# Rotation sums to GpSimd, one modulation to ScalarE, and another order of turns, norms and filler

### What is the reference?

```python
def apply_rope(x, cos, sin):
    x1, x2 = jnp.split(x, 2, axis=-1)
    return jnp.concatenate([x1 * cos - x2 * sin, x2 * cos + x1 * sin], axis=-1)

sh_m, sc_m, gt_m, sh_f, sc_f, gt_f = adaln(c, w_ada, b_ada)     # silu(c) @ w_ada + b_ada, in six
h_x = rms_norm(x, g_norm_mix) * (1 + sc_m) + sh_m               # "modulate"
q, k, v, f, gates = split_in_proj(h_x @ w_in)                   # 16 query heads, 4 key/value heads of 64
q = apply_rope(rms_norm(q, g_q), cos, sin)
k = apply_rope(rms_norm(k, g_k), cos, sin)
attn = blocked_attention(q, concat(k_ctx, k), concat(v_ctx, v)) # softmax over 2304 keys
four = fourier_mix(f)                                           # Re(DFT2) in 4 channel groups
mix = (g_attn * (attn @ w_attn_proj) + g_four * (four @ w_fourier_proj)) @ w_o
x = x + gt_m * mix
x = x + gt_f * swiglu(modulate(rms_norm(x, g_norm_ffn)), w_gate_up, w_down)
return rms_norm(x, g_final)
```

### What was edited?

GpSimd makes the sums of the rotation for all key pairs and for query groups 0 to 3 (`k_add`, `q_add`); VectorE made them. ScalarE modulates block 1 in place of GpSimd, with a semaphore of its own. TensorE transposes query groups 0 and 1 ahead of the third key pair. ScalarE's norms of x tiles 12 to 17 come earlier, the last of them ahead of the first exponential. In the plan, the late adaLN pieces stand further apart at the start, the query groups from 16 on are laid out a little later among the mixing items, and a fold stays off the edges of a unit.

```diff
@@ plan()
-            longs += [("q", 4), f[0], ("q", 5), f[1], f[2], late.pop(0), f[3], late.pop(0)]
+            longs += [("q", 4), f[0], ("q", 5), f[1], f[2], late.pop(0), f[3]]
...
-    longs += [("q", 12), ("q", 13)]
+    longs += [("q", 12), late.pop(0), ("q", 13)]
...
-        for _ in range((2 if L % 2 == 0 else 1) if nq < 28 else 1):
+        for _ in range((2 if L % 3 == 0 or L == 1 else 1) if nq < 28 else 1):
...
-                    shorts += [(b + 6 + a, "ch", fg * 4 + a) for a in range(4)]
-                    shorts += [(b + 10, "gx", fg), (b + 12, "px", fg)]
+                    at = b + 2
+                    while not 2 <= at % UB <= UB - 3:
+                        at += 1
+                    end["fold", fg] = at
+                    shorts += [(at + 4 + a, "ch", fg * 4 + a) for a in range(4)]
+                    shorts += [(at + 8, "gx", fg), (at + 10, "px", fg)]
@@ TensorE
             if i < 2:
                 q_mm(2 * i, 2 * i, 0, 1)
                 q_mm(2 * i + 1, 2 * i + 1, 0, 1)
+            if i == 1:
+                turn_q(0, 0)
+                turn_q(1, 1)
         turn_k(0)
-        for i in range(4):
-            turn_q(i, i)
+        turn_q(2, 2)
+        turn_q(3, 3)
@@ ScalarE
+        w.wait_ge(s["modp"], 5)
+        hT_done(w, NFIRST - 1)
+        for k in range(8):
+            v = hT[:, 1, k, :]
+            ins = h.activation(out=v, in_=v, func=AF.Identity, scale=mcol(0)[:, k:k + 1], bias=mcol(1)[:, k:k + 1])
+        ins.then_inc(s["moda"], 1)
         square_k(0)
...
         values(1)
+        norms_x(NFIRST // 2)
         rstd_k(1)
+        square_q(2, 2, hsq_f[0])
         rstd_q(1)
-        square_q(2, 2, hsq_f[0])
         square_q(3, 3, hsq_f[1])
+        turned_q(0, 0)
         rstd_q(2)
-        norms_x(NFIRST // 2)
+        turned_q(1, 1)
         square_k(2)
         values(2)
+        norms_x(NFIRST // 2 + 1)
         rstd_q(3)
         rstd_k(2)
         turned_k(0)
-        for i in range(4):
-            turned_q(i, i)
-        norms_x(NFIRST // 2 + 1)
+        turned_q(2, 2)
+        norms_x(NKP - 1)
+        turned_q(3, 3)
...
-            if b == 0:
-                norms_x(NKP - 1)
@@ VectorE: k_add(i) gone from the setup and the six first steps, and the sum from first_rotate(i)
...
@@ GpSimd
+        def k_add(i):
+            j = i % 2
+            w.wait_ge(s["hw"], i + 1)
+            h.tensor_tensor(out=halves(hu_k[j]), in0=halves(hu_k[j]), in1=swapped(hw_k[j]), op=ALU.add).then_inc(s["had"], 1)
+
+        def q_add(i):
+            j = i % 2
+            w.wait_ge(s["qhw"], i + 1)
+            h.tensor_tensor(out=halves(hu_f[j]), in0=halves(hu_f[j]), in1=swapped(hw_f[j]), op=ALU.add).then_inc(s["qad"], 1)
...
-        modulate(hT[:, 1, :, :], 0)
         modulate(hT[:, 2, :, :], 0)
+        k_add(0)
+        q_add(0)
+        q_add(1)
         load_k(Wq[1], wq_d[1], r["d_wq"][1], 8)
         load_k(Wf, wf_d, s["d_wf"], 8)
+        k_add(1)
+        q_add(2)
+        q_add(3)
+        k_add(2)
+        k_add(3)
         hT_done(w, 13)
         modulate(hT[:, 3, :, 0:256], 0)
+        k_add(4)
         hT_done(w, 15)
         modulate(hT[:, 3, :, 256:512], 0)
+        k_add(5)
         hT_done(w, 17)
         modulate(hcT, 1)
+        for i in (6, 7, 8):
+            k_add(i)
```

More of the change, by code:

```diff
@@ L38 @@
 SEMS = """const scond scbc tabk tabq ac acd modp sq ln rs xn xT hTe hTd mod kps vps ve qps hsq hw hred had hr hrT hrTe
- hqT hrTq kln krs qsq qhw qred qad qhr qln qra qrs modg fps fe fs ff ch che gx gxe pq pqe pp ppd px pxd ar arh ard
+ hqT hrTq kln krs qsq qhw qred qad qhr qln qra qrs moda modg fps fe fs ff ch che gx gxe pq pqe pp ppd px pxd ar arh ard
  qk exp av ave rp turn attn m0 m1 m2 m3 t0 t2 d1 d3 mt
@@ L466, in keys_values @@
                     w.wait_ge(s["mod"], 1)
+                elif i < 4:
+                    w.wait_ge(s["moda"], 1)
                 else:
-                    w.wait_ge(s["modg"], 1 if i < 4 else 2 if i < 6 else i - 3)
+                    w.wait_ge(s["modg"], 1 if i < 6 else i - 4)
                 w.wait_ge(s["d_wkv"], 16)
@@ L1016, in k_heads @@
             h.tensor_reduce(out=st(c0, 8), in_=heads(hsq_k[j]), axis=AX.X, op=ALU.add).then_inc(s["hred"], 1)
[L1018 to L1021, removed]
         def k_scale(i):
@@ L1055, in first_rotate @@
         def first_rotate(i):
-            q_rotate(i, hu_f[i % 2], hw_f[i % 2])
+            w.wait_ge(s["qad"], i + 1)
+            w.wait_ge(s["qrs"], i + 1)
+            if i >= 2:
+                w.wait_ge(s["hqT"], i - 1)
+            tt(heads(hr_q[i % 2]), heads(hu_f[i % 2]), per_head(st(32 + (i % 2) * 16, 8)), ALU.mult).then_inc(s["qhr"], 1)
         h.memset(mhalf, -0.5).then_inc(s["const"], 1)
@@ L1097, in vector @@
         k_heads(0)
-        k_add(0)
         first_heads(0)
@@ L1103, in vector @@
         k_heads(1)
-        k_add(1)
         first_rotate(1)
@@ L1110, in vector @@
         k_heads(2)
-        k_add(2)
         first_rotate(3)
@@ L1224, in read_values @@
                sums.unsqueeze(3).to_broadcast([128, 2, 4, 64]), ALU.mult).then_inc(s["ave"], 1)
-        folds = {END["f", 4 * fg + 3] + 2 + piece: (fg, piece) for fg in range(4) for piece in range(3)}
+        folds = {END["fold", fg] + piece: (fg, piece) for fg in range(4) for piece in range(3)}
         tables = {NJOIN + 1: 1, END["q", 7] + 10: 2, END["q", 15] + 10: 3}
@@ L1231, in vector @@
                 k_scale(b + NPRE - 1)
-                k_add(b + NPRE)
                 if b < 3:
```

### What did one profiled run look like?

The page is one execution under the profiler, slowest core; times in us unless marked ns, Lnnn a source line. Parts: engine busy times, 40 slices in busy tenths (PEclk is TensorE's granted clock), DMA queues, the critical chain, the costliest instruction groups (busy, mean ns, idle before and its releaser), DMA issues.

```text
span 1411.3 us, 28188 instructions; the slowest of 8 cores (1402.2 to 1411.3 us)
## 1 busy us (share of the span) xinstructions
PE 1303.4 (92%) x10768; PEld 648.0 (46%) x10768; DVE 516.4 (37%) x867; ACT 788.2 (56%) x980; POOL 155.3 (11%) x227
## 2 busy tenths in 40 slices
PE   2278989999999999999999997999999999999997
PEld 2246444444444444444444443554444444444443
DVE  3366354555234433322111232763112211124443
ACT  4057767888999989999999831672111111111111
POOL 1124111111011201100000000220000000000000
PEclk9989999999999999999999998999999999999999
DMA  9950343311412112322342378672416312023231
GB/s 238 192 115 19 57 85 61 83 39 35 80 28 53 18 38 54 54 46 45 70 80 54 63 137 190 166 233 65 90 31 119 75 30 53 8 75 120 105 120 60
DMA packets 24180, 115.86 MB, mean 82 GB/s; under 512 B 3569, under 2 KB 3698, under 8 KB 20082
## 3 DMA queue, kind: packets, MB, share of 16 engines
q0 software_dynamic: 9072, 65.54, 26.0%
q1 hardware_dynamic: 14978, 48.52, 10.2%
HBM read 162.81 MB, written 16.78 MB: 127 GB/s over the span
## 4 chain that ended last, share of the span: by engine, by line
PE 78%; DMA 8%; DVE 5%; ACT 4%; issue 3%; SPq 1%; POOL 0%; DVEq 0%; ACTq 0%; POOLq 0%
PE PS L437 44%; PE PS L523 11%; PE PS L779 11%; PE PS L539 10%; DMA SB<-w_ada 3%; DVE SB L967 3%; ACT SB L918 3%; DMA x_scratch<-SB 2%; DMA SB<-w_mix 1%; DMA SB<-x 1%; PE PS L537 1%; PE PS L642 1%; PE PS L506 0%; DVE SB L978 0%; ACT SB L824 0%
## 5 line engine op out<-in xcount | busy, mean ns | idle before, releaser
L437 PE MATMUL PS<-SB 128*128 128x512 bf16 (+1 forms) x3328 | 749.4, 374 | 19.6 <-DMA SB<-w_mix 8.6
L918 ACT ACTIVATE SB<-PS 128x1024 bf16<-128x1024 f32 x576 | 562.7, 1024 | 82.2 <-PE PS L523 74.8
L437 PEld LDWEIGHTS PS<-SB 128*128 128x128 bf16 x3328 | 304.3, 99 | 381.2 <-issue 90.9
L967 DVE TENSOR_TENSOR SB<-PS,SB 128x512 f32<-128x512 f32 (+3 forms) x294 | 194.4, 676 | 417.4 <-PE PS L437 253.4
L523 PE MATMUL PS<-SB 64*128 64x512 bf16 x1152 | 225.4, 390 | 8.1 <-ACT SB L918 5.4
L539 PE MATMUL PS<-SB 128*128 128x65 bf16 x4608 | 190.1, 194 | 0.0
L957 ACT ACTIVATE SB<-PS 128x512 f32<-128x512 f32 x88 | 52.4, 597 | 241.2 <-PE PS L437 240.1
L539 PEld LDWEIGHTS PS<-SB 128*128 128x128 bf16 x4608 | 162.1, 98 | 52.4 <-issue 50.9
L967 DVE TENSOR_TENSOR SB<-SB 128x512 f32<-128x512 f32 (+3 forms) x210 | 143.4, 694 | 41.3 <-POOL SB L1324 19.5
L779 PE MATMUL PS<-SB 128*128 128x512 bf16 x704 | 152.1, 379 | 1.0 <-DVE SB L967 1.0
L975 DVE SCALAR_TENSOR_TENSOR SB<-SB,PS 128x512 f32<-128x512 f32 x64 | 44.0, 688 | 213.7 <-PE PS L437 213.7
(11 more groups left out here) (67 smaller groups left out, 370.5 us busy)
## 6 DMA issues: line engine op xcount, KB each, us to landing
SB<-w_mix POOLq DMA_DIRECT2D x32, 896.0 KB, 7.7
SB<-x SPq DMA_DIRECT2D x32, 512.0 KB, 10.6
SB<-w_ada POOLq DMA_DIRECT2D x12, 1024.0 KB, 9.6
SB<-w_gu POOLq DMA_DIRECT2D x11, 1024.0 KB, 8.5
x_scratch<-SB SPq DMA_DIRECT2D x16, 512.0 KB, 6.6
SB<-x_scratch SPq DMA_DIRECT2D x16, 512.0 KB, 3.6
out<-SB SPq DMA_DIRECT2D x16, 512.0 KB, 2.7
SB<-w_dn POOLq DMA_DIRECT2D x2, 2048.0 KB, 19.3
```

Source lines behind the costliest of these rows:

```text
L437: ins = h.matmul(out, lhsT=lhs(k), rhs=rhs(k), start=k == 0, stop=k == n - 1 and not more)
L918: h.activation(out=PT(n), in_=bank((n % 2) * 2, 2), func=AF.Exp, scale=1.0).then_inc(s["exp"], 1)
L967: return h.tensor_tensor(out=out, in0=a, in1=b, op=op)
```

### How fast was the old version?

| | before |
|---|---|
| median of 3 runs | 1412.41 us (1412.08 to 1413.42) |
| the profiled execution | 1413.29 us, span 1411.3 us on its slowest core (1402.2 to 1411.3) |
| TensorE matmul busy | 1303.4 us, 92% |
| ScalarE / VectorE / GpSimd busy | 788.2 / 516.4 / 155.3 us |
| TensorE busy, 40 to 80 / 80 to 120 / 120 to 140 us | 19.72 / 27.21 / 17.00 us |
| TensorE busy, 160 to 180 / 220 to 260 / 300 to 400 us | 15.94 / 36.63 / 94.04 us |
| TensorE busy, 600 to 760 us | 159.23 of 160 us |
| granted clock, the cores' means | 0.983 to 0.987 |

### What was expected?

From 62 to 310 us TensorE was taken to be short of work, as the setup hands over late. Gains of 3.8 + 1 + 4.8 + 2.5 = 12.1 us, three quarters kept (9 us), gave 1403.4 us, range 1397.5 to 1410.

### Did it help?

The edit saved 0.51% of the run time.

The changed kernel takes 1406.28 us (median of 5 runs, beside 1412.41 us for the kernel before): a ratio of 0.9949 with a 95% interval of 0.9933 to 0.9965. It is faster by 6 to 7 us.

A forecast was written before the change was run, and what follows sets the result against it.

The forecast's parts named there:

- The wait for the second late adaLN piece: Attention loop: TensorE's 4.8 us wait for the second late w_ada piece goes once the pieces are spaced further apart.
- Folds off the edge of a unit: Attention loop: folds no longer meet the reading of a unit's values, so 2.5 us of 3.4 us goes.
- The setup's new order: Setup: first exponential about 1 us earlier, and the last norm's 2.8 us after it saved; 3.8 us together.
- The sums on GpSimd: Setup and first steps: sums of 0.73 us each leave VectorE; only those of two or three steps count, 1 us gained.
- A quarter returns later: Later in the kernel: part returns as waits for ScalarE, 90% busy; three quarters of 12.1 us kept, 9 us.
- The prediction's way to a slower kernel: Setup and six steps: GpSimd sums over 2 us, queued behind modulations, hold key scales; about 1416 us; chance of slower 0.06.

### Why was the prediction right, and which of its steps missed?

The prediction said 1403.4 us, range 1397.5 to 1410, faster. Measured were 1406.28 us. The direction and the range hold. Of its four terms two were right in kind and too small, one was right in kind and too large, and one had the wrong sign. Exponentials are numbered from 0 in the attention loop, two to a step, and their times are counted from the last adaLN matmul of the setup, as medians or, where said, means of the eight cores of one profile.

**The main cause.** The kernel is faster because the new order of the filler work takes two waits of TensorE, and slow matmuls behind them, out of the attention loop. With the filler plan and the folds' places alone changed, and every engine's setup as before, the kernel took 0.9932 of the time before (interval 0.9912 to 0.9952, about 1402.8 us); with all but the plan changed it took 1.0024 (1.0000 to 1.0049, about 1415.8 us).

- *The wait for the second late adaLN piece, 4.8 us: right, undersized.* The piece stood three steps behind the first, with one Fourier item between, and its 1 MB of weights had not landed. With the pieces spaced apart and nothing else changed, the kernel took 0.9945 of the time (0.9929 to 0.9962), 7.8 us less. In the full change, the stretch from exponential 36 to 48 shrank from 19.7 to 14.2 us, 5.5 us; on the profiled core, where the wait was 4.8 us, it shrank by 7.2 us. There TensorE stood still for 4.8 us of the stretch before and 0.2 after, and was busy for 16.6 us before and 14.0 after, with filler of the same length: the granted clock behind the wait was 0.61 and 0.70 for ten microseconds, four matmuls that take 1.04 us at the full clock took 1.89, and after the change the clock was 1.00. The prediction priced the wait and left out the slow matmuls behind it. The Trainium skill, "TensorE: Matmul & The Clock Gate", Part 1, says that inactivity puts the array on 1.2 GHz and activity brings 2.4 GHz back; the 0.50 measured at 230 to 235 us on the profiled core, behind its wait of 2.7 us for a unit's values, agrees; four other cores kept 1.00 behind the same wait.
- *Folds off the edge of a unit, 2.5 us of 3.4: right, undersized.* VectorE's fold of a Fourier group no longer stands ahead of its reading of a unit's values. With the folds alone moved, the kernel took 0.9977 (0.9967 to 0.9986), 3.2 us less, and the one long step went from 6.1 to 3.1 us. In the full change, the stretch from exponential 72 to 90 shrank to 20.9 us on every core: from 24.0 us on the four cores whose granted clock stayed at 1.00 (3.1 us), from 25.5 or 25.6 on three, and from 26.7 on the profiled core (5.8 us). The wait was 2.7 us on all eight, so the slower clock behind it cost nothing on four cores, 1.5 us on three and 2.7 us on one; of the 3.1 us, 0.6 are lighter filler in the stretch. Only one of the four folds met an edge.
- *The setup's new order, 3.8 us (1 us ahead of the first exponential, 2.8 behind it): right, too large.* With the full change and the sums put back on VectorE, the first exponential starts 1.6 us earlier than with the plan alone (37.4 against 39.1 us), the third 3.3 us earlier (44.8 against 48.1), and the thirteenth 2.6 us earlier (75.0 against 77.6). So 1.7 of the 2.8 us came, and 0.7 went again. ScalarE's norms, turns and modulation were worth 2.6 us together; they were not run apart. The timed runs of these two kernels, 0.9928 and 0.9932 of the time before, do not tell them apart.
- *The sums on GpSimd, 1 us gained: wrong sign.* They cost 4.2 us by the thirteenth exponential (79.2 against 75.0 us with the sums back on VectorE). The prediction counted the 0.73 us that leaves VectorE and took what is left there as unchanged. But the scale that follows is on the chain: products, scale, turn of the keys, next products. Beside GpSimd's sum of 1.26 us that scale took 1.45 us in place of 0.68; seven of the thirteen scales of the first keys and queries met a sum in this way. The Trainium skill, "SBUF — State Buffer", "Who interferes with whom", says that a VectorE instruction with two SBUF inputs contends with a GpSimd instruction that reads SBUF, over ports that are locked for one of them; the scale that started 0.37 us into a sum and ended 0.56 us after its end agrees. The prediction's way to a slower kernel named this mechanism, sums queued on GpSimd that slow VectorE and hold the key scale. It had the sum at over 2 us and the damage at 12 us, where 1.26 us and 4.2 us were measured, and so put the whole kernel on the slower side.
- *A quarter returns later, 3 us: between nothing and 1 us did.* By the medians the two stretches gained 10.2 us (5.5 + 4.7) and the end is 9.0 us earlier relative to exponential 36 (7.7 + 1.3). By the means of the eight cores they gained 9.7 us, and the end is 9.9 earlier.

Summed by the medians: 1.3 lost up to exponential 36, 10.2 gained in the two stretches, 1.2 lost elsewhere, 7.7 us in all, against 12.1 before the discount and 9 after it. By the means: 2.3 lost, 9.7 gained, 0.2 gained elsewhere, 7.6 in all. That the number came out within 3 us is in part luck: the missed sign, 5 us off, was offset by the two terms that left out the slow clock and by a discount for waits that hardly returned.

### What carries over to other kernels?

Price a wait of a full TensorE as a range, from the wait alone to the wait with a slower clock behind it: here 4.8 us of waiting gave back 7.2 us, and 2.7 us of waiting gave back 3.1 us on four cores and 5.8 us on the slowest (26.7 to 20.9 us between exponentials 72 and 90), and the slowest core sets the time. When filler moves, compare the busy time in the stretch too, before its gain is put down to a wait: 0.6 of the 3.1 us were lighter filler. Moving a small elementwise instruction from VectorE to GpSimd pays only if nothing that VectorE does meanwhile, with two SBUF operands, is on the chain; ask what runs beside the moved instruction, not only what leaves the queue. When several edits go in together, split them by where in the program they act and time the halves: here one half brought the whole gain, and the other had a gain and a loss inside it.

### What was not expected of the hardware?

A wait as short as 2.7 us left TensorE at a granted clock of 0.50 for the next five microseconds on one core, in a stretch where it had been busy at 1.00 until then; the same wait of 2.7 us in the same program left it at 1.00 on four other cores, and the stretch around it took 24.0 us there and 26.7 on the first. With the fold moved the clock stayed at 1.00 on all eight. A GpSimd sum of 128x512 f32 took 1.264 us in the mean and hardly varied (1.26 to 1.27 us), while the VectorE scale that began 0.37 us into it took 1.44 or 1.45 us against 0.68 or 0.69 alone. Where the scale began 0.20 and 0.04 us into the sum, as it did with only the six key sums of the first steps on GpSimd, it took 1.60 and 1.77 us: all but 0.13 us of the overlap was added each time. In that kernel all six key scales of the first steps met a sum, in the full change three of six.
